# The experts' loop: the scatter of token tile 0 between the second and third piece of the gate-up product, that of tile 1 ahead of the transposes

## The chip, the cores and the metric

The kernel runs on one core of a Trainium2 chip. Its time is device microseconds from launch to end; the median of several runs counts. A profiled execution gives a trace: the span from the first to the last instruction, and each instruction of TensorE (PE, with weight loads apart as PEld), VectorE (DVE), ScalarE (ACT), GpSimd (POOL) and SyncE (SP, which here only issues DMAs).

## The reference, cut to what matters

Two transformer blocks run over 256 tokens of width 1024. The second ends in a mixture of 64 experts, of which each token takes 8:

```
g, u = split(einsum('td,edf->tef', tc, w_gu), 2)
routed = einsum('tef,efd->td', silu(g) * u * gc[..., None], w_down)
```

`w_gu` is 1024 x 512 per expert (2 MB), `w_down` 256 x 1024 (1 MB); `gc` holds the routing weights, zero for experts that a token did not take. The change touches only this loop.

## The kernel before, in words

The kernel is written engine by engine: each engine has its own list of instructions, and semaphores order the lists against each other. What TensorE does first is decided by the order of the code in `pe_part` alone.

The experts' work is cut into 32 steps (`STEPS`). A step has four lanes (`LANES`), each with one expert and up to 32 seats, that is tokens of that expert. The four lanes stand side by side in the array: a matmul of a lane loads 32 columns of weights and writes 32 partitions of the output bank (column tiles). The lists and the full products before and after use the whole 128 x 128 array.

On TensorE a step `i` is, in order:

- the gate-up product (L3074): four pieces (`part` 0 to 3) of two feature chunks for four lanes, into bank 4 or 5. Piece k waits for its weights (`gu_in[k]`) and tells SP by `gu_read[k]` (for the last one `gu_full`) that their place may be overwritten;
- `scatter(i - 1, 0)` (L3004): adds the result of the step before to the rows of token tile 0 (banks 0 and 1) by a 0/1 matrix `seated`, in four full-array matmuls; it waits for both halves of `y_low` of the step before;
- `pick(q + 1, 2 * half)` (L2984): gathers token features for the next pair of steps, eight full-array matmuls into bank 6; ScalarE then packs them (L3340);
- two transposes (L3085) of `hid`, for which ScalarE's silu (L3349) and VectorE's product (L3277) must be done;
- a second `pick`, into bank 7;
- `scatter(i - 1, 1)`: the same for token tile 1 (banks 2 and 3);
- `owners(i + 1)` (L2993): sixteen tiny matmuls that find the tokens of the next step;
- the down product (L3102), column tiles again, into banks 6 and 7. It waits for the weights (`down_in`), for VectorE's copy of the transposes (`hidT`, L3280) and for ScalarE's packing of these banks.

ScalarE (`y_high`, L3355) and VectorE (`y_low`, L3287) then split the result for the scatter of the next step. In the last two steps there is nothing left to pick, and in the last one no owners. In the first there is no scatter.

SP loads the experts' weights for the next step into the same places (L3372 the pieces, L3377 `down`), a lane only if its expert is new:

```
for k in range(4):
    wait(gu_read[k], i)
    for g, (x, new) in enumerate(here):
        piece(g, x, k, cond=new)
wait(y_full, 2 * i)
for g, (x, new) in enumerate(here):
    last(g, x, cond=new)
```

In the trace each of the loop's fp32 column-tile matmuls stands as two records: a piece is 16 records, the gate-up product of a step 64, the down product 32.

Of the kernel before, what the change touches and what calls it, by code (L numbers as in the profile page):

```python
# [128 lines left out]
def program(nc, A, out, ctx):  # L129
# [2665 lines left out]
    def experts():  # L2795
# [110 lines left out]
        def pe_part(pe):  # L2906
# [70 lines left out]
            def pick(q, k):  # L2977

                bank = ps[6 + k % 2]
                for n in range(2):  # L2980
                    c = 2 * k + n
                    for t in range(T):
                        for x, part in enumerate((tok_high, tok_low)):
                            ins = mm(bank[:, n * 256:(n + 1) * 256], part[:, t, c, :],  # L2984
                                     picks[q % 2][:, t].rearrange("p m s -> p (m s)"),
                                     start=t == 0 and x == 0, stop=t == T - 1 and x == 1)
                ins.then_inc(pick_full, 1)

            def owners(i):

                for t in range(T):
                    for g in range(LANES):
                        ins = mm(ps[4 + i % 2][SEATS * g:SEATS * (g + 1), 256:258],  # L2993
                                 picks[i // 2 % 2][:, t, LANES * (i % 2) + g, :].bitcast(F32),
                                 seat[:, t, LANES * i + g, :], start=t == 0, stop=t == T - 1)
                ins.then_inc(own_full, 1)

            def scatter(i, t):

                wait(y_low_set, 2 * (i + 1))  # L3000
                wait(seated_set, i + 1)
                for n in range(2):
                    for part in (y_high, y_low):
                        mm(ps[2 * t + n][:], seated[i % 2][:, t * P:(t + 1) * P], part[:, n, :],  # L3004
                           start=False, stop=False, skip_group_check=True)
# [58 lines left out]
            for i in range(STEPS):  # L3064
                q, half = i // 2, i % 2
                more = q + 1 < NOCT
                wait(packed_set, 4 * (q + 1))
                wait(own_set, i + 1)
                for part in range(4):
                    wait(gu_in[part], 16 * LANES * (i + 1))  # L3070
                    for c in range(PIECE_C * part, PIECE_C * (part + 1)):
                        for g, s in enumerate(lanes):
                            at = half * P + g * SEATS
                            ins = mm(ps[4 + half][SEATS * g:SEATS * (g + 1), :],  # L3074
                                     packed[q % 2][:, c, at:at + SEATS], wide[s][:, c, :],
                                     start=c == 0, stop=c == DC - 1, skip_group_check=True)
                    ins.then_inc(gu_read[part], 1)
                if i:
                    scatter(i - 1, 0)
                if more:  # L3080
                    wait(picks_set, q + 2)
                    pick(q + 1, 2 * half)
                wait(hid_set, i + 1)
                for j in range(2):
                    ins = tr(ps[4 + half][:, j * P:(j + 1) * P], hid[:, j * P:(j + 1) * P],  # L3085
                             ident[:])
                ins.then_inc(hidT_full, 1)
                if more:
                    pick(q + 1, 2 * half + 1)
                if i:  # L3090
                    scatter(i - 1, 1)
                if i + 1 < STEPS:
                    owners(i + 1)
                wait(down_in, 16 * LANES * (i + 1))
                wait(hidT_set, i + 1)
                for n in range(2):
                    if more:
                        wait(packed_set, 4 * (q + 1) + 2 * half + n + 1)
                    for j in range(2):
                        for g, s in enumerate(lanes):  # L3100
                            r = slice(SEATS * g, SEATS * (g + 1))
                            ins = mm(ps[6 + n][r, :], hidT[:, j, r],  # L3102
                                     down[s][:, j, n * 512:(n + 1) * 512],
                                     start=j == 0, stop=j == 1, skip_group_check=True)
                    ins.then_inc(y_full, 1)
# [251 lines left out]
        def sp_part(sp):  # L3357
# [44 lines left out]
            for i in range(1, STEPS):  # L3402
# [6 lines left out]
                for g, (x, new) in enumerate(here):  # L3409
                    last(g, x, cond=new)  # L3410
                here = ahead
        return (pe_part, vec_part, act_part, sp_part), pool_part

    if "F" in STAGES:
# [130 lines left out]
```

## Time and profile before

| | |
|---|---|
| median of 3 runs | 1563.35 us (1562.57 to 1565.52) |
| the profiled execution | 1560.63 us, span 1558.9 us |
| granted TensorE clock, mean | 0.989 |
| PE busy | 1485.7 us, 95% |
| DVE, ACT, POOL busy | 735.4, 555.2, 133.2 us |
| the experts' steps 1 to 31 | from about 1075 to 1549 us |

PE busy counts matmuls whose ends are modelled and that overlap, so it does not tell how much of the array is used. What decides is which wait ends last in a stretch: the chain of work that ended last shows it.

### The profile page before, as it was taken

To read this page: it belongs to the slowest core of one execution; us is meant where nothing else is said; L and a number is where in the kernel's file an instruction comes from. 1 tells how busy PE (TensorE), PEld (TensorE's weight loads), DVE (VectorE), ACT (ScalarE), POOL (GpSimd) and SP (SyncE) were. 2 spreads that over 40 slices of the span, in tenths; PEclk is the share of its full clock that TensorE was granted. 3 is DMA by queue.
4 is the path that set the end of the run, shared out by engine and by line. 5 is a ranking of instruction groups with operands and counts; after the bars stand their busy time and mean duration, and the time that the engine had idled before them with its cause. 6 is when DMAs were issued, how large, how long until landed. Compare 5 with 4: busy or idle time off the path is not lost.

```text
span 1558.9 us, 28023 instructions
## 1 busy us (share of the span) xinstructions
PE 1485.7 (95%) x10770; PEld 1036.3 (66%) x10770; DVE 735.4 (47%) x1235; ACT 555.2 (36%) x917; POOL 133.2 (9%) x116
## 2 busy tenths in 40 slices
PE   7999999999999899999999899998989999989987
PEld 7999978757697799997987745563434444434442
DVE  5555447255564565554899856351112212222223
ACT  5333343152342443334456670231222222222221
POOL 3200010100000000000677200000000000000000
PEclk9999999999999999999999999898999999999999
DMA  9946383231346484545754533249997987888984
GB/s 328 304 162 204 119 310 141 84 108 55 125 160 218 143 287 162 188 162 208 250 197 162 190 108 128 96 180 395 346 409 287 354 336 263 321 334 337 345 340 158
DMA packets 158300, 350.96 MB, mean 225 GB/s; under 512 B 12687, under 2 KB 59999, under 8 KB 157792
## 3 DMA queue, kind: packets, MB, share of 16 engines
q1 hardware_dynamic: 154544, 343.05, 61.0%
q0 software_dynamic: 1792, 3.09, 0.8%
q10 hardware_dynamic: 1840, 3.17, 0.5%
q8 instruction: 78, 1.28, 0.3%
q14 instruction: 46, 0.38, 0.1%
HBM read 579.89 MB, written 2.16 MB: 373 GB/s over the span
## 4 chain that ended last, share of the span: by engine, by line
PE 78%; DMA 8%; DVE 4%; SPq 4%; ACT 3%; issue 2%; DVEq 0%; ACTq 0%
PE bank L696 15%; PE bank L3074 9%; PE bank L655 8%; PE bank L3102 6%; PE bank L2245 6%; PE bank L1104 4%; DMA ring<-in_w_exp_down 4%; DMA ring<-in_w_exp_gu 3%; PE bank L3004 3%; PE bank L1841 3%; PE bank L2257 3%; PE bank L2984 3%; PE bank L1858 2%; PE bank L2230 2%; SPq L3372 2%
## 5 line engine op out<-in xcount | busy, mean ns | idle before, releaser
L696 PE MATMUL bank<-x_high,w_high 128*128 128x256 f32 x640 | 181.2, 283 | 1.0 <-DVE w_low L769 1.0
L696 PE MATMUL bank<-x_low,w_high 128*128 128x256 f32 x640 | 180.9, 283 | 0.0
L696 PE MATMUL bank<-x_high,w_low 128*128 128x256 f32 x640 | 180.0, 281 | 0.0
L769 DVE TENSOR_TENSOR w_low<-ring,w_high 128x2048 fp32r<-128x2048 f32 x60 | 137.4, 2292 | 78.0 <-ACT w_high L734 78.0
L734 ACT ACTIVATE w_high<-ring 128x2048 fp32r<-128x2048 f32 x60 | 114.5, 1912 | 63.0 <-PE bank L655 59.2
L3102 PE MATMUL bank<-ring,arena 128*32 128x512 f32 x1024 | 118.8, 605 | 7.6 <-DMA ring<-in_w_exp_down 7.6
L3074 PE MATMUL bank<-ring,xn 128*32 128x512 f32 x1024 | 115.4, 599 | 9.3 <-DMA ring<-in_w_exp_gu 9.3
L696 PEld LDWEIGHTS bank<-x_high,w_low 128*128 128x128 f32 x640 | 121.5, 190 | 0.0
L696 PEld LDWEIGHTS bank<-x_high,w_high 128*128 128x128 f32 x640 | 120.0, 188 | 1.9 <-DVE w_low L769 1.2
L696 PEld LDWEIGHTS bank<-x_low,w_high 128*128 128x128 f32 x640 | 120.4, 188 | 0.7
L3074 PE MATMUL bank<-ring,xT 128*32 128x512 f32 x1024 | 114.5, 593 | 6.4 <-DMA ring<-in_w_exp_gu 6.4
L3277 DVE SCALAR_TENSOR_TENSOR arena<-bank,arena 128x256 f32<-128x256 f32 x32 | 15.5, 484 | 216.6 <-ACT arena L3349 216.6
L3074 PEld LDWEIGHTS bank<-ring,xn 128*32 128x32 f32 x1024 | 33.3, 111 | 88.0 <-issue 76.0
L2456 DVE SCALAR_TENSOR_TENSOR bank<-arena,sm,bank 128x256 f32<-128x256 f32 x232 | 91.1, 482 | 0.0
L3349 ACT ACTIVATE arena<-bank 128x256 f32<-128x256 f32 x32 | 12.3, 384 | 220.1 <-PE bank L3074 220.1
L2170 POOL TENSOR_TENSOR ring_low<-ring,ring_tail 128x2048 fp32r<-128x2048 f32 x19 | 87.5, 4622 | 31.3 <-ACT ring_tail L603 31.3
L3074 PEld LDWEIGHTS bank<-ring,xT 128*32 128x32 f32 x1024 | 32.9, 110 | 85.0 <-issue 70.1
L3287 DVE TENSOR_TENSOR y_low<-bank,y_high 128x512 fp32r<-128x512 f32 x64 | 44.3, 692 | 92.2 <-ACT y_high L3355 92.2
L3355 ACT ACTIVATE y_high<-bank 128x512 fp32r<-128x512 f32 x64 | 38.2, 597 | 106.4 <-PE bank L3102 106.4
L3102 PEld LDWEIGHTS bank<-ring,arena 128*32 128x32 f32 x1024 | 31.1, 112 | 67.4 <-issue 59.5
L748 ACT ACTIVATE arena<-bank 128x256 f32<-128x256 f32 x44 | 16.9, 384 | 157.8 <-PE bank L696 147.1
L603 ACT ACTIVATE ring_tail<-ring 128x2048 fp32r<-128x2048 f32 x31 | 59.3, 1917 | 31.6 <-PE bank L1841 15.9
(611 smaller groups left out, 2906.7 us busy)
## 6 DMA issues: line engine op xcount, KB each, us to landing
ring<-in_w_exp_gu SPq DMA_DIRECT2D x512, 512.0 KB
ring<-in_w_exp_down SPq DMA_DIRECT2D x128, 1024.0 KB
ring<-in_w_in SPq DMA_DIRECT2D x42, 768.0 KB, 6.2
ring<-in_ffn_w_gate SPq DMA_DIRECT2D x21, 1024.0 KB, 6.0
ring<-in_ffn_w_up SPq DMA_DIRECT2D x21, 1024.0 KB, 8.4
ring<-in_ffn_w_down SPq DMA_DIRECT2D x21, 1024.0 KB, 10.1
ring<-in_w_ada SPq DMA_DIRECT2D x24, 768.0 KB, 5.8
ring<-in_w_in SPq DMA_DIRECT2D x21, 512.0 KB, 7.2
```

The lines of the kernel that those rows point to most:

```text
L603: a.eng.activation(half.high, half.cut(wide[b % NS], half.k), ACT.Copy)\
L655: ins = pe.eng.matmul(ff_bank(t, m)[:], ff_h[x][:, a % 2, f, t * P:(t + 1) * P], (last_down if last else ff_w[2])[w][:, f, m * 512:(m + 1) ...
L696: ins = pe.eng.matmul(bank[:, k * S:(k + 1) * S], ff_w[f][w][:, c, k, :], (x_high, x_low)[x][:, c, :], start=c == 0 and i == 0, stop=c == ...
L734: ac.eng.activation(high[:], raw_piece(s, p), ACT.Copy).then_inc(high_set[p], 1)
L769: v.eng.tensor_tensor(low[:], raw_piece((base + a) % NS, p), high[:].bitcast(F32), ALU.subtract).then_inc(low_set[p], 1)
L1104: ins = mm(ps[b][:, k * S:(k + 1) * S], w[:, c, (f + k) * P:(f + k + 1) * P], xT[:, c, :], start=c == 0, stop=c == DC - 1)
L1841: ins = mm(ps[b][:, k * S:(k + 1) * S], (high, low)[w][:, c, at], parts[x][:, c, :], start=c == i == 0, stop=c == DC - 1 and i == 2, skip_ ...
L2170: eng.tensor_tensor(half.low, half.cut(wide[half.block % NS], half.k), half.high.bitcast(F32), ALU.subtract).then_inc(pool_low, 1)
L2245: ins = mm(ps[b][:], x_parts[x][:, 4 * m + c, t * P:(t + 1) * P], (high, low)[w][:, c, :], start=m == c == i == 0, stop=m == 1 and c == 3 ...
L2456: ins = stt(so_far if i < TAPS - 1 else acc[:, c, :], src, taps[:, c, i:i + 1], so_far, ALU.mult, ALU.add)
L3074: ins = mm(ps[4 + half][SEATS * g:SEATS * (g + 1), :], packed[q % 2][:, c, at:at + SEATS], wide[s][:, c, :], start=c == 0, stop=c == DC - ...
L3102: ins = mm(ps[6 + n][r, :], hidT[:, j, r], down[s][:, j, n * 512:(n + 1) * 512], start=j == 0, stop=j == 1, skip_group_check=True)
```

## The change

The two scatters move within the step on TensorE; nothing is added or removed, and no other engine's list changes.

```diff
                     ins.then_inc(gu_read[part], 1)
-                if i:
-                    scatter(i - 1, 0)
+                    if part == 1 and i:
+                        scatter(i - 1, 0)
                 if more:
                     wait(picks_set, q + 2)
                     pick(q + 1, 2 * half)
+                if i:
+                    scatter(i - 1, 1)
                 wait(hid_set, i + 1)
                 for j in range(2):
                     ins = tr(ps[4 + half][:, j * P:(j + 1) * P], hid[:, j * P:(j + 1) * P],
@@
                 if more:
                     pick(q + 1, 2 * half + 1)
-                if i:
-                    scatter(i - 1, 1)
                 if i + 1 < STEPS:
                     owners(i + 1)
```

TensorE's list in step 2, from the down product of step 1 to the first pick. Here `ring` are the experts' weights, `xT` the packed tokens; `x32` counts matmuls of that form in a row. Before:

```order
L3102 MATMUL bank<-ring,arena 32x512 x16
L3074 MATMUL bank<-ring,xT 32x512 x32
L3004 MATMUL bank<-y_high,seated_81 128x512
L3004 MATMUL bank<-y_low,seated_81 128x512
L3004 MATMUL bank<-y_high,seated_81 128x512
L3004 MATMUL bank<-y_low,seated_81 128x512
L2984 MATMUL bank<-picks_78,tokens_high 128x256
```

And now:

```order
L3102 MATMUL bank<-ring,arena 32x512 x16
L3074 MATMUL bank<-ring,xT 32x512 x16
L3004 MATMUL bank<-y_high,seated_81 128x512
L3004 MATMUL bank<-y_low,seated_81 128x512
L3004 MATMUL bank<-y_high,seated_81 128x512
L3004 MATMUL bank<-y_low,seated_81 128x512
L3074 MATMUL bank<-ring,xT 32x512 x16
L2984 MATMUL bank<-picks_78,tokens_high 128x256
```

The run of 32 column-tile matmuls is now two runs of 16 with four full-array matmuls between them.

The end of TensorE's list of the same step, from the last matmuls of the second pick to the down product. Before:

```order
L2984 MATMUL bank<-picks_78,tokens_high 128x256
L2984 MATMUL bank<-picks_78,tokens_low 128x256
L3004 MATMUL bank<-y_high,seated_81 128x512
L3004 MATMUL bank<-y_low,seated_81 128x512
L3004 MATMUL bank<-y_high,seated_81 128x512
L3004 MATMUL bank<-y_low,seated_81 128x512
L2993 MATMUL bank<-arena,picks_80 32x2 x8
L3102 MATMUL bank<-ring,arena 32x512 x16
```

And now, with the next gate-up product behind it:

```order
L2984 MATMUL bank<-picks_78,tokens_high 128x256
L2984 MATMUL bank<-picks_78,tokens_low 128x256
L2993 MATMUL bank<-arena,picks_80 32x2 x8
L3102 MATMUL bank<-ring,arena 32x512 x16
L3074 MATMUL bank<-ring,xT 32x512 x16
```

The second scatter no longer stands between the transposes and the down product.

TensorE's list of the last step (no pick, no owners; L3085 are the transposes). Before:

```order
L3074 MATMUL bank<-ring,xT 32x512 x32
L3004 MATMUL bank<-y_high,seated_79 128x512
L3004 MATMUL bank<-y_low,seated_79 128x512
L3004 MATMUL bank<-y_high,seated_79 128x512
L3004 MATMUL bank<-y_low,seated_79 128x512
L3085 MATMUL bank<-ident,arena 128x128 x2
L3004 MATMUL bank<-y_high,seated_79 128x512
L3004 MATMUL bank<-y_low,seated_79 128x512
L3004 MATMUL bank<-y_high,seated_79 128x512
L3004 MATMUL bank<-y_low,seated_79 128x512
L3102 MATMUL bank<-ring,arena 32x512 x16
```

And now, from the first scatter on (the transposes have become L3087 by the moved lines):

```order
L3004 MATMUL bank<-y_high,seated_79 128x512
L3004 MATMUL bank<-y_low,seated_79 128x512
L3074 MATMUL bank<-ring,xT 32x512 x16
L3004 MATMUL bank<-y_high,seated_79 128x512
L3004 MATMUL bank<-y_low,seated_79 128x512
L3004 MATMUL bank<-y_high,seated_79 128x512
L3004 MATMUL bank<-y_low,seated_79 128x512
L3087 MATMUL bank<-ident,arena 128x128 x2
L3102 MATMUL bank<-ring,arena 32x512 x16
```

The transposes and the down product are neighbours here.

## Rows read from the trace of the kernel before

**Rows 1.** The page: the chain that ended last, shares by engine.
```profile
PE 78%; DMA 8%; DVE 4%; SPq 4%; ACT 3%; issue 2%; DVEq 0%; ACTq 0%
```
**Rows 2.** The chain in order of time, one step: start us, us, engine, line, count.
```profile
1186.21 6.87 PE bank L3074 x64
1193.07 1.12 PE bank L3004 x4
1194.20 0.95 PE bank L2984 x8
...
1196.32 0.93 PE bank L3004 x4
1197.48 3.46 PE bank L3102 x32
1200.95 6.87 PE bank L3074 x64
```
**Rows 3.** Windows: stretch, us, busy by engine, PEclk, DMA share, GB/s; step 5, 18; sum of six.
```profile
1134.41:1149.76 15.35, 14.95 (x146) 6.65 (x142) 3.65 (x8) 3.83 (x8) 0.00 (x0) 1.00 1.03 409
...
1334.52:1350.52 16.00, 15.14 (x146) 6.50 (x142) 2.81 (x6) 3.83 (x8) 0.00 (x0) 1.00 0.86 344
...
sum 91.78, PE 89.85 PEld 39.69 DVE 18.53 ACT 22.98 POOL 0.00; mean PE 14.98 PEld 6.61 DVE 3.09 ACT 3.83 POOL 0.00
```
**Rows 4.** Windows of steps 6, 21, 28 and 29: their sum.
```profile
sum 76.38, PE 60.97 PEld 26.44 DVE 12.07 ACT 15.34 POOL 0.00; mean PE 15.24 PEld 6.61 DVE 3.02 ACT 3.84 POOL 0.00
```
**Rows 5.** Timeline, PE: start us, us, line; end of a wait for a piece in step 2.
```profile
1094.80 1.92 PE L3074 MATMUL bank<-ring,xT 128*32 128x512 f32 x16 [0.41 <-DMA ring<-in_w_exp_gu]
```
**Rows 6.** The same view, a wait for the down weights in step 6.
```profile
1167.83 3.64 PE L3102 MATMUL bank<-ring,arena 128*32 128x512 f32 x32 [1.38 <-DMA ring<-in_w_exp_down]
```
**Rows 7.** Windows at the start of steps 3 and 28 (columns as in rows 3).
```profile
1105.50:1107.00 1.50, 1.50 (x17) 0.40 (x13) 0.62 (x1) 0.00 (x0) 0.00 (x0) 1.00 0.00 0
...
1488.00:1489.50 1.50, 1.50 (x20) 0.46 (x16) 0.48 (x2) 0.60 (x1) 0.00 (x0) 1.00 0.00 0
```
**Rows 8.** Timeline, PE, step 0: the pick behind the gate-up product.
```profile
1062.32 0.39 PE L2984 MATMUL bank<-picks,tokens_high 128*128 128x256 f32 x1
1062.54 0.28 PE L2984 MATMUL bank<-picks,tokens_low 128*128 128x256 f32 x1
```
**Rows 9.** Timeline of the last step, transposes to down product, PE and DVE.
```profile
1543.80 0.44 PE L3085 MATMUL bank<-ident,arena 128*128 128x128 f32 x2
...
1544.35 0.42 DVE L3280 COPY arena<-bank 128x256 f32<-128x256 f32 x1 [0.60 <-PE bank L3085]
...
1544.78 0.39 PE L3004 MATMUL bank<-y_low,seated 128*128 128x512 f32 x1
...
1545.10 3.64 PE L3102 MATMUL bank<-ring,arena 128*32 128x512 f32 x32
```
**Rows 10.** Timeline of step 9, 1200 to 1213 us: start us, us, engine, line, idle before.
```profile
1200.76 7.05 PE L3074 MATMUL bank<-ring,xn 128*32 128x512 f32 x64
...
1201.77 0.69 DVE L3287 TENSOR_TENSOR y_low<-bank,y_high 128x512 fp32r<-128x512 f32 x1 [1.03 <-ACT y_high L3355]
...
1203.47 8.36 SPq L3372 DMA_DIRECT2D ring<-in_w_exp_gu  x16
...
1206.77 0.13 PEld L3074 LDWEIGHTS bank<-ring,xn 128*32 128x32 f32 x4 [0.30 <-issue]
1207.74 0.19 PEld L3004 LDWEIGHTS bank<-y_high,seated 128*128 128x128 f32 x1 [0.84 <-issue]
...
1209.73 0.38 PE L3085 MATMUL bank<-ident,arena 128*128 128x128 f32 x2
...
1209.99 2.36 ACT L3340 ACTIVATE xT<-bank,modulation_columns 128x256 f32<-128x256 f32 x4 [1.67 <-PE bank L2984]
...
1210.22 0.42 DVE L3280 COPY arena<-bank 128x256 f32<-128x256 f32 x1 [1.31 <-PE bank L3085]
...
1212.06 3.62 PE L3102 MATMUL bank<-ring,arena 128*32 128x512 f32 x32
```

## The prediction

> **What bounds the kernel now.** The page's chain of work that ended last comes first: TensorE holds 78% of it, DMA 8% [rows 1]. So I read where in the changed loop TensorE sets the pace and where it waits for weights. The chain in order of time gives a step without a wait: from one gate-up product to the next it is TensorE's work end to end, 1186.21 to 1200.95, 14.74 us [rows 2]. Most of steps 1 to 29 have this length. I then cut the loop into steps (windows from SP's first issue of `down` to the next) and looked for longer ones. Six wait for a piece of gate-up weights: together 91.78 us, 3.34 more than six times 14.74 [rows 3]. The trace shows where: sixteen records stand behind the wait, so it is the last piece, part 3 [rows 5]. Three more, steps 6, 21 and 29, end in a wait for `down` [rows 6]; with step 28, whose window is cut a little late, these are 76.38 us, 17.42 more than four steps [rows 4]. Between these the weights don't bound: at the start of steps 3, 20 and 28 no DMA moves at all for 1.5 us (the first and the last are shown) [rows 7]. TensorE paces most steps, DMA nine of them.
>
> **The change part by part.** All work stays; its neighbours change. What a change of neighbours costs can be read: the scatter directly behind the gate-up product takes 1.12 us on the chain, the same four matmuls behind a pick 0.93 [rows 2]. Going from column tiles to the full array costs 0.19 or 0.20. Step 0, which has no scatter, shows the pick paying it: its first two matmuls stand 0.22 apart [rows 8], where eight in the middle of a step take 0.95, 0.12 each [rows 2]; 0.10 is lost there and the like ahead of the first. So the pick inherits the scatter's price behind the gate-up product, and scatter 0 in mid-product pays it once more. The way back, from the scatter to column tiles, is seen in the last step: 0.32 from the last scatter matmul to the down product [rows 9] against a spacing of 0.93/4 = 0.23, so 0.09. One more such pair, **p = 0.29 us** a step.
>
> The trace of before has no scatter inside a gate-up product, so p is bounded: from below by nothing, if the two directions hid behind the weights' loads; from above by the weight-load queue, which stands idle 0.84 ahead of the scatter [rows 10]: if all of that were lost and the way back added, less the 0.30 by which the queue pauses ahead of any round of loads [rows 10], 0.63. A middle price is what the product pays when it starts again after a DMA wait: 1.92 for sixteen records [rows 5] instead of 6.87/4 = 1.72, which with 0.29 makes 0.49. I take 0.29: the same kinds of instruction meet in those rows.
>
> A rule of the Trainium skill speaks against the change too: TensorEngine Tiling (Array Packing), Key Properties, says that changing the tiling mode, unlike changing the tile, drains TensorE. With the figures of TensorE: Matmul & The Clock Gate, Single matmul latency and Back-to-back issue gap, (398 + 512)/2.4 = 379 ns alone and 216 in a row, an estimate is 0.16 us a drain and 0.33 a pair; by it the time would be 1569.4 instead of what follows. The trace agrees that both ways cost something, 0.29 together [rows 2, 9].
>
> Do the waits that scatter meets in its new places cost anything? Three covers have to hold, read in one step of the timeline [rows 10].
> - Scatter 0 needs `y_low`, ready at 1201.77 + 0.69 = 1202.46. It now starts half a product after 1200.76, at 1204.2: 1.7 to spare.
> - The transposes need `hid`, which follows the product's end. In between stood scatter 0 and a pick, now a pick and scatter 1, the same eight and four matmuls: this wait can't change.
> - The down product needs `hidT`. The copy ends at 1210.64, 0.91 after the transposes began. The down product came 2.33 after them; without the 0.93 of scatter 1 it comes after 1.40. About 0.4 is left of 1.4. The packing of banks 6 and 7 starts 0.93 earlier for its first half, and for its second ends near where it did, 1212.35; bank 7 is wanted half a down product after 1211.1, at 1212.85. Both just hold.
>
> SP's queue: pieces 2 and 3 are released p + 0.93 = 1.2 later. SP issues its sixteen DMAs in 8.36 us from 1203.47 [rows 10], so the last four from about 1209.7; piece 3 was free at 1207.6 and is now at 1208.9. Piece 2: free at 1207.1, issued at 1207.7. Neither DMA starts later, and `down`, released by the step's end, only by the delay carried so far.
>
> Now the sum, as the delay of the end of the loop.
> - 29 steps with picks and scatters at 0.29: **+8.4**.
> - The six waits at part 3: TensorE comes there 1.2 later (scatter 0 is already done) while the weights land when they did. The longest wait is 16.00 - 14.74 = 1.26 [rows 3], so with the delay carried in all six vanish: **-3.3**.
> - The waits for `down`: their end is set by DMA, whose work runs without a gap from steps 3, 20 and 28 on [rows 7]. What TensorE loses in between is lost in the wait: four steps before and in the first, less the 15.35 - 14.74 = 0.61 that step 5 gave back [rows 3], and two each in the others: 4p - 0.6 + 4p = **-1.7**.
> - The last two steps have no pick. There scatter 1 was the only cover between the transposes and the down product. In the last step the copy ends at 1544.77, 0.97 after the transposes; adding 0.05 for the signal, the down product starts 1.02 after them instead of 1.30 [rows 9]. So it gains 0.28 there and pays 0.93 + 0.29 for scatter 0 in the product: +0.94. Step 30 has the owners in that place, hidden in the same wait, some 0.14 less. Together **+1.7**.
>
> That is 23p - 1.54 = **+5.1 us**. Against the profiled execution's own 1560.63 it is 1565.7; that execution lies 2.7 below the median of the runs, so I forecast 1563.35 + 5.1 = **1568.5 us** (0.33% slower). A measurement of this kernel can tell about 0.2%, 3.1 us, from no change.
>
> **The rivals.**
> - *DMA paces the whole loop.* Then every 0.29 is lost in the next wait, and only the last two steps' 1.7 remain: 1565.1. For it: 20.8 us of waits. Against it: DMA stands still at the start of steps 3, 20 and 28 [rows 7], waiting for TensorE.
> - *The pair is free* (the other side: not slower). TensorE changes over in the shadow of weight loads, p = 0; then 23p - 1.54 = -1.5, 1561.8. It decides from p below 0.07, where the sum turns. Against it: 1.12 against 0.93 in one step [rows 2].
> - *The pair is dearer*, as after a DMA wait (0.49): +9.7, 1573.1; at 0.63 +12.9, 1576.3.
> - *The cover of `hidT` or of the packed bank is too short.* Only 0.4 is left; if the copy came 0.7 later, 0.3 would lie open in each step, as p = 0.59: +12.0, 1575.4. Against it: neither VectorE nor ScalarE has other work ahead of these.
>
> **How the numbers follow.** Forecast 0.59 (its own range 1566 to 1571.5, p from 0.2 to 0.4); DMA paces 0.13; free pair 0.08; dearer 0.11; short cover 0.09. The range runs from the lower part of the DMA case to the dearer pair at 0.5: 1563.2 to 1574; outside stay the free pair and the worst of the last two, under 0.2. Slower by over 0.2%: the forecast but 0.04, the dearer pair and the short cover, 0.74. Within 0.2%: those 0.04, the DMA case and half the free pair, 0.21. Faster, if the pair even gained: 0.05.
>
> **What would show it.** A step without a wait takes 15.03 instead of 14.74. The scatter in mid-product costs 1.12 or more on the chain, the first pick some 1.15 instead of 0.95, the second scatter 0.93. The six waits for part 3 are gone or under 0.1, those for `down` stay. No step but the last two shows TensorE waiting for VectorE's copy ahead of the down product. I am wrong if unstalled steps stay at 14.74 (free pair), if they are 15.2 or more (dearer, or a wait at L3102, which tells the two apart), or if the steps are longer and the loop is not.

## The result, and the profile after

The changed kernel takes 1576.86 us (median of 4 runs, 1573.76 to 1577.6) against 1562.96 of before: ratio 1.0082, 95% interval 1.0061 to 1.0104. The medians differ by 13.9 us; the ratio's interval spans 9.5 to 16.3. It is slower, as forecast, but by far more than 5.1, and outside the range.

The page's chain of work that ended last has moved from DMA and SP to TensorE (shares by engine; compare [rows 1]):

```profile
PE 84%; DMA 6%; DVE 4%; ACT 3%; SPq 1%; issue 1%; DVEq 0%; ACTq 0%
```

The chain in order of time gives a step without a wait (start, us, engine, line; compare [rows 2]):

```profile
1192.88 3.43 PE bank L3074 x32
1196.31 1.13 PE bank L3004 x4
1197.43 3.57 PE bank L3074 x32
1201.00 1.15 PE bank L2984 x8
1202.15 0.93 PE bank L3004 x4
1203.30 0.95 PE bank L2984 x8
1204.49 3.46 PE bank L3102 x32
1207.95 3.43 PE bank L3074 x32
```

It lasts 1207.95 - 1192.88 = 15.07 us, 0.33 more than before. Going into the full array costs 1.13 - 0.93 = 0.20 in mid-product, and the pick behind the product pays the same, 1.15 against 0.95. The way back shows as 3.57 for the second half of the product against 3.43 for the first: 0.14. Together that is the step's 0.33, to a hundredth.

The windows of the six steps that had waited for a last piece, the first of them (step 2) and the sum of all (columns as in [rows 3]):

```profile
1093.36:1108.42 15.06, 15.06 (x146) 6.61 (x142) 2.80 (x6) 3.83 (x8) 0.00 (x0) 1.00 0.93 357
...
sum 90.36, PE 90.36 PEld 39.60 DVE 18.53 ACT 22.99 POOL 0.00; mean PE 15.06 PEld 6.60 DVE 3.09 ACT 3.83 POOL 0.00
```

All six are steps without a wait now: six times 15.06.

TensorE's timeline where steps 6, 21 and 29 end their wait for the down weights (the last column is the idle time before the row; compare [rows 6]):

```profile
1172.46 5.34 PE L3102 MATMUL bank<-ring,arena 128*32 128x512 f32 x32 [2.33 <-DMA ring<-in_w_exp_down]
...
1404.68 5.28 PE L3102 MATMUL bank<-ring,arena 128*32 128x512 f32 x32 [2.72 <-DMA ring<-in_w_exp_down]
...
1531.33 5.10 PE L3102 MATMUL bank<-ring,arena 128*32 128x512 f32 x32 [2.27 <-DMA ring<-in_w_exp_down]
```

Here is what the forecast did not have: the down product that took 3.64 takes 5.1 to 5.34, in all three. Three windows show why (columns as in [rows 3]): in the wait of step 6, in the first part of its down product, and over that product's last records:

```profile
1169.50:1171.75 2.25, 0.63 (x20) 0.41 (x18) 0.51 (x2) 1.13 (x2) 0.00 (x0) 1.00 1.04 411
1172.50:1174.75 2.25, 2.25 (x12) 0.58 (x16) 0.00 (x0) 0.00 (x0) 0.00 (x0) 0.50 1.01 404
1176.25:1178.50 2.25, 2.25 (x28) 0.67 (x24) 0.69 (x1) 1.13 (x2) 0.00 (x0) 1.00 0.03 13
```

The granted clock is 1.00, 2.4 GHz, in the wait, 0.50, 1.2 GHz, in the first part of the down product, and 1.00 again before the product ends at 1177.80. In the first window TensorE stood idle for 1.62 of the 2.25 us, and 2.33 us in all ahead of the product.

The last step, timeline of PE and DVE (compare [rows 9]):

```profile
1559.74 0.44 PE L3087 MATMUL bank<-ident,arena 128*128 128x128 f32 x2
1560.29 0.43 DVE L3280 COPY arena<-bank 128x256 f32<-128x256 f32 x1 [0.60 <-PE bank L3087]
1560.86 1.50 PE L3102 MATMUL bank<-ring,arena 128*32 128x512 f32 x12 [0.68 <-DVE arena L3280]
```

The down product starts 1.12 after the transposes, having waited for the copy, where the forecast had 1.02. (The view cuts the product at its window's end.)

Before the loop nothing differs in the program, yet the profiled executions reach the end of step 0 at 1074.84 us (before) and 1078.31 (changed). Executions scatter there by several us, as the runs below show. So the loop is compared by itself, from the end of step 0 to that of step 30 (SP's first issue of `down` after each): 461.24 before, 472.44 now, +11.2; with the last step, 12.99 and 14.06 from product to end, +12.3.

### The profile page after: what moved, and what is told of

Its sections match the earlier page's. It is cut to its first block, busy times and chain, and to the rows that moved or that the text cites. A ratio compares the mean times of both kernels' runs of the same rounds, so it can differ in the third digit from the quotient of the medians.

```text
span 1574.7 us, 28023 instructions
## 1 busy us (share of the span) xinstructions
PE 1501.7 (95%) x10770; PEld 1037.1 (66%) x10770; DVE 735.4 (47%) x1235; ACT 555.1 (35%) x917; POOL 133.3 (8%) x116
## 4 chain that ended last, share of the span: by engine, by line
PE 84%; DMA 6%; DVE 4%; ACT 3%; SPq 1%; issue 1%; DVEq 0%; ACTq 0%
PE bank L696 15%; PE bank L3074 12%; PE bank L655 8%; PE bank L3102 8%; PE bank L2245 5%; PE bank L1104 4%; DMA ring<-in_w_exp_down 4%; PE bank L3004 4%; PE bank L2984 3%; PE bank L1841 3%; PE bank L2257 3%; PE bank L1858 2%; PE bank L2230 2%; PE bank L1113 2%; PE bank L1372 2%; ACT arena L2752 1%
## 5 line engine op out<-in xcount | busy, mean ns | idle before, releaser
L3102 PE MATMUL bank<-ring,arena 128*32 128x512 f32 x1024 | 123.3, 624 | 12.0 <-DMA ring<-in_w_exp_down 10.9
L3349 ACT ACTIVATE arena<-bank 128x256 f32<-128x256 f32 x32 | 12.3, 385 | 252.1 <-PE bank L3074 252.1
L1104 PE MATMUL bank<-xT,ring 128*128 128x256 f32 x320 | 70.5, 380 | 0.3 <-DMA ring<-in_w_in 0.3
```

Of the source, the lines that this page charges most:

```text
L1104: ins = mm(ps[b][:, k * S:(k + 1) * S], w[:, c, (f + k) * P:(f + k + 1) * P], xT[:, c, :], start=c == 0, stop=c == DC - 1)
L3102: ins = mm(ps[6 + n][r, :], hidT[:, j, r], down[s][:, j, n * 512:(n + 1) * 512], start=j == 0, stop=j == 1, skip_group_check=True)
```

## The experiments

Two theories were put up. The first: the loss comes from the move of tile 0, by the pair of changes of mode in each step and by the fall of the clock in three. The second: it comes from the move of tile 1, which bares a wait ahead of the down product. The table has all runs; "loop" is steps 1 to 30 in the profiled execution, and the ratio that of the times against runs of before taken alongside. The kernels traced a second or third time ran once each, so they have no ratio.

| kernel | loop, us | step without wait | down products of steps 6, 21, 29 | ratio, 95% interval |
|---|---|---|---|---|
| before | 461.24 | 14.74 | 3.64, 3.64, 3.64 | 1 |
| before, again | 463.17 | 14.74 | 5.34, 3.64, 3.64 | |
| changed | 472.44 | 15.07 | 5.34, 5.28, 5.10 | 1.0082 (1.0061 to 1.0104) |
| changed, second | 471.39 | 15.08 | 5.18, 5.04, 3.64 | |
| changed, third | 471.73 | 15.08 | 5.34, 5.34, 5.22 | |
| tile 0 only | 475.72 | 15.30 | 5.17, 5.34, 3.64 | 1.0105 (1.0075 to 1.0135) |
| tile 1 only | 464.39 | 14.74 | 3.64, 3.64, 3.64 | 1.0010 (0.9991 to 1.0030) |
| before, tile 0 moved in the three | 466.23 | 14.74 | 3.64, 5.19, 5.34 | 1.0022 (1.0002 to 1.0041) |
| changed, tile 0 back in the three | 468.20 | 15.08 | 3.64, 3.64, 3.64 | 1.0059 (1.0039 to 1.0079) |
| changed, waits filled | 467.72 | 15.07 | 3.64, 3.64, 3.64 | 1.0028 (1.0004 to 1.0051) |
| tile 0 in two halves | 475.17 | 15.40 | 3.64, 3.64, 3.64 | 1.0116 (1.0088 to 1.0144) |
| the same, again | 477.89 | 15.40 | 3.64, 5.34, 5.34 | |
| before, tile 0 moved in steps 2, 13, 18 | 460.46 | 14.74 | 3.64, 3.64, 3.64 | 0.9996 (0.9976 to 1.0016) |

**Tile 0 only.**

```diff
-                if i:
-                    scatter(i - 1, 0)
+                    if part == 1 and i:
+                        scatter(i - 1, 0)
```

> Only the scatter of tile 0 moves into the gate-up product; that of tile 1 stays behind the second pick. Theory: the loss of the change has two sources, both in the move of tile 0: one more pair of changes between column tiles and full array (0.33 us in every step without a wait) and a longer idle ahead of the down product in the three steps that wait for DMA there, in which TensorE's granted clock falls (about 1.6 us each). It must then be here in full, and a little more, because with tile 1 left behind only one pick stands between the product and the transposes, so some 0.2 us of the wait for silu and product lie open: unstalled steps 15.25, the kernel 13 to 17 us slower than before. Rival: the loss comes from tile 1, whose removal bares the wait for the copied transposes or for the packed banks: unstalled steps below 14.9, the kernel within 4 us of before.

It came out 17 us slower (1580.36 against 1563.1), just above the expected range. The chain of one step in order of time:

```profile
1209.76 3.43 PE bank L3074 x32
1213.19 1.13 PE bank L3004 x4
1214.32 3.57 PE bank L3074 x32
1217.89 1.15 PE bank L2984 x8
...
1219.04 0.44 PE bank L3085 x2
1219.48 0.95 PE bank L2984 x8
```

In the kernel before the same chain has the transposes (L3085) at 0.22, in the step of [rows 2]:

```profile
1195.15 0.22 PE bank L3085 x2
```

They take 0.44 here: with one pick ahead of them instead of a pick and a scatter, they come before `hid` is ready. So the two moves belong together; tile 1 ahead of the transposes keeps that wait covered. The move of tile 0 alone gives the whole loss, and the second theory falls.

**Tile 1 only.**

```diff
+                if i:
+                    scatter(i - 1, 1)
                 wait(hid_set, i + 1)
...
-                if i:
-                    scatter(i - 1, 1)
                 if i + 1 < STEPS:
```

> Only the scatter of tile 1 moves ahead of the transposes; that of tile 0 stays behind the gate-up product. Theory: unstalled steps stay at 14.74 to 14.8, the clock stays at full in the three waits for the down weights, the last two steps lose some 0.6 us each to the wait for the copy: 0 to 2 us slower, not to be told from before. Rival (the bared copy or packing wait is the loss): unstalled steps 15.0 or more and 8 us or more slower.

Its times can't be told from before's. Its loop is 3.2 us longer in this trace, but 1.7 of that stands in step 1. In this trace the down product of step 0 took 3.64 us instead of 6.41, so TensorE came early to step 1 and waited there for weights; the next kernel, whose steps 0 and 1 are the same as before's, does so too (16.40 instead of 14.72). Unstalled steps keep 14.74, so neither the copy of the transposes nor the packing opens a wait in them. The last two steps do; TensorE's timeline has the idle time ahead of the down product there:

```profile
1538.21 3.64 PE L3102 MATMUL bank<-ring,arena 128*32 128x512 f32 x32 [0.44 <-DVE arena L3280]
...
1551.66 3.64 PE L3102 MATMUL bank<-ring,arena 128*32 128x512 f32 x32 [0.68 <-DVE arena L3280]
```

**Before, with tile 0 moved in the three waiting steps alone.**

```diff
-                if i:
+                    if part == 1 and i in (6, 21, 29):
+                        scatter(i - 1, 0)
+                if i and i not in (6, 21, 29):
                     scatter(i - 1, 0)
```

> The kernel before, with the scatter of tile 0 between the second and third piece in steps 6, 21 and 29 alone, the three that end in a wait for the down weights. Theory: the extra pair disappears in these waits, but TensorE idles some 0.9 us longer ahead of the down product, its clock falls to half there and the down product takes 5.1 to 5.3 instead of 3.64: 4 to 5.5 us slower. Rival: the slow down products of the changed kernel have another cause (the weights' arrival, or delays carried into these steps): 0 to 1 us slower, clock at full.

The times say 2.75 us slower, where 4 to 5.5 were expected; the interval, 0.3 to 6.4, still allows that. In the traced execution the clock fell in two of the three steps (L3104 is the down product here, two lines lower in this file):

```profile
1170.38 3.64 PE L3104 MATMUL bank<-ring,arena 128*32 128x512 f32 x32 [2.10 <-DMA ring<-in_w_exp_down]
...
1523.03 5.34 PE L3104 MATMUL bank<-ring,arena 128*32 128x512 f32 x32 [2.03 <-DMA ring<-in_w_exp_down]
```

At 2.10 the clock stayed, at 2.03 it fell. The two falls make 3.25 of the 5.0 us by which this loop is longer; 1.7 more stand in step 1, as in the kernel above. So the length of the idle alone does not decide; the expectation was too sure.

**The changed kernel, with tile 0 back in these three.**

```diff
-                    if part == 1 and i:
+                    if part == 1 and i and i not in (6, 21, 29):
                         scatter(i - 1, 0)
+                if i in (6, 21, 29):
+                    scatter(i - 1, 0)
```

> The changed kernel, with the scatter of tile 0 put back behind the gate-up product in steps 6, 21 and 29 alone. Theory: the clock stays at full in the three waits, the pairs remain: 4 to 5.5 us faster than the changed kernel, 7 to 9 slower than before. Rival: as the changed kernel, 12 to 14 us slower than before, down products of 5 us in the three steps.

It is 7.9 us slower than before, as expected. All three down products take 3.64 again, for instance:

```profile
1166.34 3.64 PE L3104 MATMUL bank<-ring,arena 128*32 128x512 f32 x32 [1.47 <-DMA ring<-in_w_exp_down]
...
1397.08 3.64 PE L3104 MATMUL bank<-ring,arena 128*32 128x512 f32 x32 [1.74 <-DMA ring<-in_w_exp_down]
```

**The changed kernel, with the waits filled.** Sixteen matmuls that nothing reads stand ahead of the wait.

```diff
+                if i in (6, 21, 29):
+                    wait(hidT_set, i + 1)
+                    for _ in range(16):
+                        mm(ps[4 + half][:, 256:512], tok_high[:, 0, 0, :],
+                           tok_high[:, 0, 0:2, :].rearrange("p c n -> p (c n)"),
+                           start=True, stop=True, skip_group_check=True)
                 wait(down_in, 16 * LANES * (i + 1))
```

> The changed kernel, with sixteen matmuls of 256 columns that nothing reads (into the spent half of the gate-up bank, 1.9 us at 0.12 each) ahead of the wait for the down weights in steps 6, 21 and 29. Theory: the idle ahead of the down product shrinks from 2.3 to 2.7 us to below 1, the clock stays at full, the down products take 3.64 again: 4 to 5 us faster than the changed kernel although it does more work, 7 to 9 slower than before. Rival: the down product is slow for another reason than TensorE's idling (weights that arrive while it runs): as the changed kernel, or slower by up to 1.

The timeline (L3108 is the down product):

```profile
1164.71 3.64 PE L3108 MATMUL bank<-ring,arena 128*32 128x512 f32 x32 [0.24 <-DMA ring<-in_w_exp_down]
...
1395.50 3.64 PE L3108 MATMUL bank<-ring,arena 128*32 128x512 f32 x32 [0.93 <-DMA ring<-in_w_exp_down]
...
1520.56 3.64 PE L3108 MATMUL bank<-ring,arena 128*32 128x512 f32 x32 [0.15 <-DMA ring<-in_w_exp_down]
```

More work, and the loop is 4.7 us shorter than the changed kernel's (467.72 against 472.44; 4.1 against the mean of three). The weights came at much the same time (93.9 us after the end of step 0 in step 6, 94.2 in the changed kernel), so it was TensorE's idling that made the down product slow. The times agree: 0.6 to 8.0 us slower than before (95%), wholly below the changed kernel's 9.5 to 16.3. The median gained more than forecast, 4.6 slower than before instead of 7 to 9; the interval leaves 7 to 8 open.

**Tile 0 in two halves.** `scatter` takes the halves to do as a third argument.

```diff
-                    if part == 1 and i:
-                        scatter(i - 1, 0)
+                    if part in (1, 2) and i:
+                        scatter(i - 1, 0, (part - 1,))
```

> The changed kernel, with the scatter of tile 0 in two halves of two matmuls, behind the second and behind the third piece. Theory: every entry into and return from the full array costs 0.33 us together, whatever stands between, so unstalled steps take 15.40 instead of 15.07 and the kernel is 7 to 10 us slower than the changed one. Rival: the 0.33 goes with the matmuls moved (their weights' loads) and not with the changes of mode: unstalled steps within 0.1 of 15.07.

The chain of one step:

```profile
1185.35 3.43 PE bank L3074 x32
1188.78 0.67 PE bank L3004 x2
1189.44 1.85 PE bank L3074 x16
1191.30 0.66 PE bank L3004 x2
1191.96 1.85 PE bank L3074 x16
1193.81 1.14 PE bank L2984 x8
```

Two matmuls cost 0.67 instead of 0.93/2 = 0.47, and each piece behind them 1.85 instead of 3.43/2 = 1.72: 0.20 and 0.13 for each pair. Steps take 15.40, 0.33 more again. The same number of matmuls is moved as in the changed kernel, so the cost goes with the changes between the two products and not with the matmuls moved.

What it is in such a change isn't separated. The array goes from column tiles to the full array, but the matmuls change too: the product's stand as two records each, the scatter's, on operands rounded to fp32r, as one. Within the full array the pick behind the transposes, which aren't rounded, starts slowly as well (the changed kernel's timeline):

```profile
1202.92 0.38 PE L3087 MATMUL bank<-ident,arena 128*128 128x128 f32 x2
1203.06 0.36 PE L2984 MATMUL bank<-picks,tokens_high 128*128 128x256 f32 x1
1203.26 0.28 PE L2984 MATMUL bank<-picks,tokens_low 128*128 128x256 f32 x1
```

Its first two matmuls stand 0.20 apart instead of 0.12, so the tiling need not be the whole cause.

The kernel is 16 us slower than before, where the changed kernel was 13.9; I had expected 7 to 10 more than the changed one. The loops show why it was less: of 29 times 0.33, the eight steps ahead of the waits for `down` lose theirs in these waits, which leaves 21 x 0.33 = 6.9; and in the first execution no clock fell, 4.8 less, in the second two instead of three, some 1.6 less. That makes 2.1 and 5.3 more than the changed kernel; measured are 475.17 - 472.44 = 2.7 and 5.5.

**Before, with tile 0 moved where TensorE had waited longest for a last piece.** The edit is that of the three steps above, with (2, 13, 18).

> The kernel before, with the scatter of tile 0 between the second and third piece in steps 2, 13 and 18 alone, where TensorE waited longest for a last piece. Theory: there the scatter and its pair of changes fill the wait, these steps take 15.07 instead of 15.15 to 16.00, all others stay: 0.5 to 1.5 us faster than before by the trace, not to be told by the times. Rival: the waits move to another place: nothing gained.

Windows of the three steps:

```profile
1096.68:1111.98 15.30, 15.29 (x146) 6.54 (x142) 2.81 (x6) 3.84 (x8) 0.00 (x0) 1.00 0.91 360
...
1341.82:1357.12 15.30, 15.29 (x146) 6.54 (x142) 2.81 (x6) 3.84 (x8) 0.00 (x0) 1.00 0.88 350
```

They take 15.30, not 15.07, since tile 1 stayed behind and `hid` lay bare as in the first experiment. Step 18 took 16.00 in one trace of before but 15.34 in the second, so not even its gain is sure; steps 2 and 13 gained nothing, and the times can't tell the kernel from before. No version here beats the kernel before.

**Four more executions.** The changed kernel was traced twice more, the kernel with two halves and the kernel before once more, to see what is chance.

> The changed kernel once more, for its trace. If the fall of the clock belongs to the place of the scatter, the down products of steps 6, 21 and 29 take 5.1 to 5.4 us again and the loop (steps 1 to 30) is within 1 us of 472.4. If it is chance, one or more of the three take 3.64 and the loop is some 1.6 us shorter for each.

> The kernel with the scatter of tile 0 in two halves once more, for its trace. There the idle ahead of the down products was 2.3 to 2.75 us, as in the changed kernel, and the clock stayed at full. If the place of the scatter decides, it stays at full again in all three steps; if it is chance, it falls in some.

> The changed kernel a third time, for its trace; expectations as for the second.

> The kernel before once more, for its trace. If the 3.5 us by which the changed kernel's profiled execution was late at the end of step 0, ahead of everything that the change touches, are the scatter of executions, this one ends step 0 anywhere from 1070 to 1082 us; its loop (steps 1 to 30) is 461 again, and no down product of steps 6, 21 and 29 is slow.

The changed kernel's clock fell in two and in three of its three waits, so in 8 of 9 over three executions. With two halves it fell in 2 of 6, at idle times no shorter. The kernel before had one too this time, which was not expected, after 1.72 us:

```profile
1172.75 5.34 PE L3102 MATMUL bank<-ring,arena 128*32 128x512 f32 x32 [1.72 <-DMA ring<-in_w_exp_down]
```

Its loop took 463.17 instead of 461, some 1.7 of that in this product. And the end of step 0 came at 1079.73 in this execution of before, at 1079.35 and 1081.43 in those of the changed kernel, at 1070.80 in the filled one: what comes ahead of the loop scatters by more than ten us whatever the kernel, and the 3.5 us of the two profiles shown first are part of that.

## Why the prediction was wrong

**The sign** was right, and so was the mechanism as far as it went: TensorE pays for one more pair of changes in each step without a wait, 15.07 us against a forecast of 15.03. That is about half of what the loop lost. Most of the other half is paid in the steps that wait for `down`, where the forecast had a gain.

**The pair** was 0.29 and measured 0.33. The way in was read rightly (0.20), the way back was 0.14 instead of 0.09: it had been read from the gap ahead of the first record alone, while the whole half product comes out 0.14 longer, between that and the 0.20 of the prediction's middle price. As p counts 23 times in the sum, this is 0.9 us. The Trainium skill's rule (TensorEngine Tiling (Array Packing), Key Properties) with the figures of TensorE: Matmul & The Clock Gate (Single matmul latency, Back-to-back issue gap) gave 0.33 as an estimate. The trace agrees with the sum, 0.33 to 0.34, but has 0.20 and 0.14 where the estimate has twice 0.16, and whether it is the mode that costs was not separated.

**The covers.** `y_low`, `hid` and SP's issue held. The copy and the packed bank held too in the steps with picks: tile 1 alone leaves them at 14.74.

**The six waits for a last piece** vanished: -3.3 as forecast.

**The last two steps** cost 14.0 - 13.06 and 14.06 - 12.99, together 2.0 instead of 1.7. Of this 0.1 is the dearer pair; the other 0.2 is the wait for the copy, some 0.10 longer than forecast in each.

**The step that failed is "the waits for `down`: their end is set by DMA"**, with its -1.7. That holds for the start of the down product, not for its end. It took TensorE's idle time as free. The scatter that now comes early leaves 0.93 less to do behind the last piece, so TensorE stands idle ahead of the down product for 2.3 to 2.7 instead of 1.35 to 1.9 us, its clock falls, and 32 records take 1.70, 1.64 and 1.46 longer: **+4.8 in the profiled execution**. That the idling brings the fall is shown from three sides, each in one traced execution: filling the wait keeps the clock in all three steps, putting the scatter back there keeps it in all three, and moving it there alone brings the fall in two of three.

TensorE need not idle for longer in sum for this. Its waits of step 21 in the kernel before:

```profile
1383.93 1.93 PE L3074 MATMUL bank<-ring,xn 128*32 128x512 f32 x16 [0.82 <-DMA ring<-in_w_exp_gu]
1387.76 1.93 PE L3074 MATMUL bank<-ring,xn 128*32 128x512 f32 x16 [1.91 <-DMA ring<-in_w_exp_gu]
...
1396.01 3.64 PE L3102 MATMUL bank<-ring,arena 128*32 128x512 f32 x32 [1.91 <-DMA ring<-in_w_exp_down]
```

And in the changed kernel, ahead of the wait of 2.72 shown above:

```profile
1396.57 1.92 PE L3074 MATMUL bank<-ring,xn 128*32 128x512 f32 x16 [1.38 <-DMA ring<-in_w_exp_gu]
```

That is 4.64 us in three waits against 4.10 in two: less idle time, but more of it in one piece. Step 29 is alike; in step 6, whose weights came later, the sum grew from 6.48 to 7.05.

The trace of before even had the sign, in step 0, of which the prediction read only the pick (timeline of the kernel before):

```profile
1068.10 6.41 PE L3102 MATMUL bank<-ring,arena 128*32 128x512 f32 x32 [2.93 <-DMA ring<-in_w_exp_down]
```

The down product behind 2.93 us of waiting takes 6.41 instead of 3.64; the granted clock is 0.50 from 1067 to 1073.

None of the signs of being wrong that the prediction lists came, since none looked at how long a product takes behind a wait. And that 1576.86 lies beside the dearer pair's 1576.3 is chance: at 0.63 a step without a wait would take 15.37.

**The sum**: 5.1 forecast, 4.8 for the clock, 0.9 for the pair, 0.2 for the copy in the last steps make 11.0 of the loop's 12.3. Most of the rest is the arrival of the down weights in step 6: counted from the end of step 0 they ended the wait at 92.99 before and at 94.15 in the changed kernel, 1.2 later, where I had none. In the other executions it was 94.03 and 93.31 (changed) and 93.02 (before), and 95.04 with tile 1 only, where step 0 ended early by its fast down product. Such differences come from the executions too, and what the 1.2 is wasn't tried. The times differ by 13.9. With the last step the loops of the three traces of the changed kernel and the two of before differ by 9.3 to 12.3; what is left is no more than the interval (9.5 to 16.3) and the scatter ahead of the loop allow.

**What stays open** is what, beside the length of the idle, decides whether the clock falls. Of the waits ahead of the down products in the table, the filled kernel's apart, 21 were of 2.03 us or more and 14 of these brought it; of 15 of up to 1.95, one. But the changed kernel had 8 of 9 and the two halves 2 of 6 at the same lengths. Their stretches ahead of the wait differ (less idle between the pieces in the halves), which may be it; I did not separate it from chance. The Trainium skill, TensorE: Matmul & The Clock Gate, Part 1, says that the clock follows the engine's recent activity and that the same kernel gives different counts of slow matmuls from run to run. The second executions agree: three, two and three slow down products in the changed kernel, none and one in the kernel before.

## What to carry to other kernels

Filling a wait with work from behind it is worth nothing if a second wait follows: the work is missing there, and the idle time moves into that wait. Before an idle time on TensorE is counted as free, look at how long the next matmuls take after the longest idle in the trace of before. And each excursion from a column-tiled fp32 product to full-array matmuls and back has a price, here a third of a microsecond, so keep matmuls of one kind together.

## What the runs showed of the hardware that was not expected

- A fall of TensorE's granted clock from 1.00 to 0.50 made a product of 3.64 us 1.4 to 1.7 longer each time, in the steps of the table, and it came after idle times as short as 1.72 us at the end of a stretch with several waits for DMA; it is not the same in every execution.
- A change from column-tiled fp32 matmuls to full-array rounded ones and back cost 0.20 + 0.14 us, whether two or four matmuls stood between.
- The part of the program ahead of the loop, identical in all kernels, ended anywhere from 1070.8 to 1082.0 us: so spans of single executions can't be compared to better than that.
